# Prefix state of an HGRN2 layer: keys times token rows, and the value weights once at the end

**Trace summary.** How to read it: one execution, slowest core, us unless ns; L and a number is a source line. 1 busy time by engine, 2 the same in 40 slices (tenths; PEclk the granted TensorE clock), 3 DMA queues, 4 the chain that set the end, 5 groups by cost and what they waited for, 6 DMA issues and landing times.

```text
span 646.2 us, 10750 instructions; the slowest of 8 cores (640.4 to 646.2 us)
## 1 busy us (share of the span) xinstructions
PE 610.2 (94%) x4580; PEld 561.3 (87%) x4580; DVE 375.8 (58%) x528; ACT 336.4 (52%) x456; POOL 17.5 (3%) x35
## 2 busy tenths in 40 slices
PE   3698799999999999999999999999999999999994
PEld 3696688888788798998989997799999999999994
DVE  3583514354553632988978887346765756444356
ACT  3574734646565545756674654534654545333331
POOL 5000000000000000110000000000000000000000
PEclk9798899999999999999999999999999999999998
DMA  8687512222250300454256554544555364655611
GB/s 230 226 246 226 210 64 94 70 93 97 66 196 25 100 7 2 131 164 149 66 150 232 200 174 160 188 137 158 171 187 204 133 229 161 204 187 182 184 61 66
DMA packets 26495, 94.19 MB, mean 146 GB/s; under 512 B 3360, under 2 KB 4416, under 8 KB 25808
## 3 DMA queue, kind: packets, MB, share of 16 engines
q1 hardware_dynamic: 24416, 86.03, 40.1%
q0 software_dynamic: 2032, 7.47, 3.6%
HBM read 89.80 MB, written 3.69 MB: 145 GB/s over the span
## 4 chain that ended last, share of the span: by engine, by line
PE 83%; DVE 7%; DMA 4%; ACT 3%; issue 1%; SPq 0%; DVEq 0%; ACTq 0%
PE ps L356 74%; DMA w_raw<-in_w_all 4%; PE ps L478 2%; PE ps L725 1%; PE ps L678 1%; PE ps L545 1%; DVE w_lo L1152 1%; PE ps L461 1%; ACT w_hi L791 0%; PE ps L462 0%; PE ps L470 0%; PE ps L469 0%; DVE res_lo L1149 0%; ACT L772 0%; ACT kk L878 0%
## 5 line engine op out<-in xcount | busy, mean ns | idle before, releaser
L1152 DVE TENSOR_TENSOR w_lo<-w_raw,w_hi 128x1024 fp32r<-128x1024 f32 x104 | 124.6, 1222 | 89.9 <-ACT w_hi L791 89.8
L356 PE MATMUL ps<-a_lo,w_hi 128*128 128x260 f32 (+1 forms) x512 | 148.2, 289 | 16.7 <-DVE w_lo L1152 13.8
L791 ACT CAST w_hi<-w_raw 128x1024 fp32r<-128x1024 f32 x104 | 106.8, 1047 | 90.5 <-PE ps L356 84.1
L356 PE MATMUL ps<-a_hi,w_hi 128*128 128x260 f32 (+1 forms) x512 | 146.1, 285 | 0.0
L356 PE MATMUL ps<-a_hi,w_lo 128*128 128x260 f32 (+1 forms) x512 | 146.0, 285 | 0.0
L356 PEld LDWEIGHTS ps<-a_lo,w_hi 128*128 128x128 f32 x512 | 98.0, 191 | 18.4 <-DVE w_lo L1152 14.1
L356 PEld LDWEIGHTS ps<-a_hi,w_lo 128*128 128x128 f32 x512 | 98.2, 192 | 0.1
L356 PEld LDWEIGHTS ps<-a_hi,w_hi 128*128 128x128 f32 x512 | 98.1, 192 | 0.0
L356 PE MATMUL ps<-res_lo,xh 128*128 128x512 f32 x224 | 90.3, 403 | 6.8 <-ACT vp L891 3.6
L356 PE MATMUL ps<-res_hi,xh 128*128 128x512 f32 x224 | 89.8, 401 | 0.0
L356 PE MATMUL ps<-res_hi,xl 128*128 128x512 f32 x224 | 89.7, 400 | 0.0
(11 more groups left out here) (294 smaller groups left out, 968.2 us busy)
## 6 DMA issues: line engine op xcount, KB each, us to landing
w_raw<-in_w_all SPq DMA_DIRECT2D x128, 512.0 KB, 4.6
xr<-in_x_pre_t SPq DMA_DIRECT2D x14, 512.0 KB, 4.1
xn<-in_x_pre SPq DMA_DIRECT2D x14, 512.0 KB, 4.5
x<-in_x_own_t SPq DMA_DIRECT2D x1, 1040.0 KB, 7.4
x<-in_mem_t SPq DMA_DIRECT2D x4, 256.0 KB, 9.3
out_mk<-mk_out POOLq DMA_DIRECT2D x2, 512.0 KB, 8.0
mem_again<-in_mem_t SPq DMA_DIRECT2D x1, 1024.0 KB, 7.6
mk<-out_mk POOLq DMA_DIRECT2D x1, 1024.0 KB, 8.9
```

Of the source, the lines that this page charges most:

```text
L356: m = nc.tensor.matmul(out, l, r, start=first and i == 0, stop=last and i == 2)
L791: m = nc.scalar.copy(hi, w_raw[:, n % RAW])
L1152: m = nc.vector.tensor_tensor(lo, raw, hi.bitcast(F32), ALU.subtract)
```

**Timings so far.**

- median of 3 runs: 647.39 us (646.88 to 648.52)
- the profiled execution's own time: 647.95 us
- its span on the slowest core (core 6): 646.2 us
- spans of all cores: 640.4 to 646.2 us
- PE, DVE, ACT busy: 610.2, 375.8, 336.4 us

**Task.**

```
hn = rmsnorm(x, g_mix);  z = hn @ w_in            # zq, zf, zi, zg, zu, zv: 512 columns each
f = lb + (1.0 - lb) * sigmoid(zf);  k = (1.0 - lb) * sigmoid(-zf);  v = zi
S_new = exp(b_last)[..., None] * S + einsum('bshk,bshv->bhkv', k * exp(b_last - b), v)   # b = cumsum(log f)
mem_n = rmsnorm(mem_prompt, g_mem);  mk = mem_n @ w_ck;  mv = mem_n @ w_cv
```

**Patch.** The state is the sum over chunks of kd transposed times (x W_i). It is now taken as (kd transposed times x) W_i: per chunk `keys_by_rows` multiplies the token rows of x, split, by `kd`, split, for eight 128-feature blocks (24 matmuls of 512 columns), and W_i is applied once, after the last chunk, with 32 float32 matmuls of 128 columns. Of the eight blocks three (HELD) stay in PSUM banks 3 to 5 over the whole prefix. Five (ADDED) are made for each pair of chunks in two alternating banks (`added_bank`), and DVE adds each into SBUF (`summed_up` into `acc`); block n waits until block n - 2 has been added. The rows of x take part in the split too (`rows_high`, `rows_low`), and kd as well (`keys_high`, the second half of `keys`). The token's RMS factor goes from vp into the keys. `project(i, 1)`, `values`, `state` are gone. The weights of zi are loaded and split later, in the ring, for the own tokens only, and raw once more (`w_i`, 1 MB).

The list of each engine is new. The program starts with zf of chunks 0 to 2, whose inputs come in four pieces each beside the four weight pairs of zf; memory keys ck0 and ck1 are made between chunks 5 and 6 and 7; then a loop over pairs j = 3 to 6. On PE:

```
+            def held_rows(i):
+                pe.wait_ge(S("rows_lo"), i + 1)
+                pe.wait_ge(S("kd_low"), i + 1)
+                for b in range(HELD):
+                    m = keys_by_rows(i, b, 3 + b, i == 0, i == CH - 1)
+                m.then_inc(S("held_done"), 1)
+            def added_rows(j):
+                for b in range(ADDED):
+                    n = ADDED * j + b
+                    if n >= 2:
+                        pe.wait_ge(S("acc_done"), n - 1)
...
+                    for i in (2 * j, 2 * j + 1):
+                        m = keys_by_rows(i, HELD + b, added_bank(n), i == 2 * j, i == 2 * j + 1)
+                    m.then_inc(S("added_done"), 1)
...
+            for p in range(4):
+                pe.wait_ge(S("w_lo"), p + 1)
+                for i in range(3):
+                    pe.wait_ge(S("ramp_lo"), 2 * p + 1 + i // 2)
...
+            project(3)
+            project(4, range(4))
+            suffix(0)
+            project(4, range(4, 7))
+            whole(0)
+            suffix(1)
+            project(4, range(7, 8))
+            held_rows(0)
+            whole(1)
+            held_rows(1)
+            added_rows(0)
+            project(5, range(4))
+            suffix(2)
+            project(5, range(4, 8))
+            whole(2)
+            suffix(3)
+            pe.wait_ge(S("acc_done"), ADDED)
+            memory_keys(0, range(2))
+            whole(3)
+            memory_keys(0, range(2, 4))
+            held_rows(2)
+            held_rows(3)
+            pe.wait_ge(S("mk_kept"), 1)
+            added_rows(1)
+            mem_sum()
+            for j in range(3, PAIRS_OF_CHUNKS):
+                project(2 * j, range(4))
+                suffix(2 * j - 2)
+                project(2 * j, range(4, 8))
...
+                whole(2 * j - 2)
+                suffix(2 * j - 1)
+                project(2 * j + 1, range(4))
+                whole(2 * j - 1)
+                project(2 * j + 1, range(4, 8))
...
+                held_rows(2 * j - 2)
+                held_rows(2 * j - 1)
...
+                added_rows(j - 1)
...
+            own_features("zf", ZF_BANKS, (0,))
             suffix(CH - 2)
...
+            held_rows(CH - 2)
+            held_rows(CH - 1)
+            pe.wait_ge(*made("zf"))
+            added_rows(PAIRS_OF_CHUNKS - 1)
+            pe.wait_ge(S("e_ready"), CH)
+            pe.wait_ge(S("held_kept"), 1)
+            features("zv", 0, a_hi, a_lo, part=range(1))
+            pe.wait_ge(S("w_i_in"), 16)
+            pe.wait_ge(S("acc_done"), PAIRS_OF_CHUNKS * ADDED)
+            for h in range(H):
+                c = slice(h * P, h * P + P)
+                for b in range(KD):
+                    left = held[:, b, c] if b < HELD else acc[:, b - HELD, c]
+                    m = nc.tensor.matmul(ps[:, 7, c], left, w_i[:, b, c], start=(b == 0), stop=(b == KD - 1))
+            m.then_inc(S("state_done"), 1)
+            features("zv", 0, a_hi, a_lo, part=range(1, 4))
...
-            pe.wait_ge(S("zv_out"), 1)
-            own_features("zi", range(4), range(4)).then_inc(S("own_done"), 1)
+            pe.wait_ge(*made("zv"))
+            features("zi", 0, a_hi, a_lo)
```

On DVE, in the loop over pairs:

```
+            def summed_up(j, blocks):
+                for b in blocks:
+                    n = ADDED * j + b
+                    dve.wait_ge(S("added_done"), n + 1)
+                    src, g = ps[:, added_bank(n), :], g_mix[:, HELD + b:HELD + b + 1]
...
+                        m = nc.vector.scalar_tensor_tensor(acc[:, b, :], src, g, acc[:, b, :], ALU.mult, ALU.add)
+                    m.then_inc(S("acc_done"), 1)
...
+                x_rstd(j)
+                gates(j)
...
+                summed_up(j - 1, range(0, 3))
+                logarithms(j)
+                summed_up(j - 1, range(3, ADDED))
+                if 2 * j + 3 < CH:
+                    x_low(2 * j + 3)
+                if j == 4:
+                    folded(yt[:], xo_squares[:], xo_squares[:], "xo_sq", 1, "xo_red")
+                rows_low(2 * j)
+                rows_low(2 * j + 1)
+                if j == 5:
+                    feed(FIRST["zv"] + 2)
+                    newton(var[:], y0[:], yt[:], rb[:], "first_guess", 2)
+                if j == 6:
+                    feed(FIRST["zq"])
```

More of the change, by code:

```diff
@@ L281, in _ @@
-            chunk(2)
             chunk(3)
+            chunk(4)
             chunk_rows(2)
-            sp.wait_ge(S("mem_lo"), KD)
-            sp.wait_ge(S("mem_sq"), 1)
-            sp.dma_start(x[:], I["x_own_t"]).then_inc(S("x_in"), 16)
[L288 to L295, removed]
+            chunk_rows(3)
@@ L355, in passes @@
                 for i, (l, r) in enumerate(((lhs[0], rhs[1]), (lhs[1], rhs[0]), (lhs[0], rhs[0]))):
-                    m = nc.tensor.matmul(out, l, r, start=first and i == 0, stop=last and i == 2)
+                    m = nc.tensor.matmul(out, l, r, start=first and i == 0, stop=last and i == 2, skip_group_check=True)
                 return m
@@ L471, in whole @@
                                  ).then_inc(S("whole_done"), 1)
-            def state(i):
-                pe.wait_ge(S("kd_ready"), i + 1)
-                pe.wait_ge(S("v_out"), i + 1)
-                for h in range(H):
-                    c = slice(h * P, h * P + P)
-                    m = nc.tensor.matmul(ps[:, 7, c], kd[:, i % 2, c], vp[:, i % 3, c], start=(i == 0 and h == 0),
-                                         stop=(i == CH - 1), skip_group_check=True)
-                m.then_inc(S("state_done"), 1)
@@ L482, in _, with keys_by_rows @@
[L482 to L499 removed]
+            def keys_by_rows(i, b, bank, first, last):
+                c = slice(b * P, b * P + P)
+                return passes(ps[:, bank, :], (x_rows[:, i % 4, 1, c], x_rows[:, i % 4, 0, c]), (kd_hi[:, i % 2, :], kd_lo[:, i % 2, :]),
+                              first, last)
@@ new lines, in _ @@
+            keys(1)
+            x_low(5)
+            gates(1)
+            summed_up(0, range(0, 1))
+            mem_low(0)
+            summed_up(0, range(1, 2))
+            mem_low(1)
+            logarithms(1)
+            summed_up(0, range(2, 3))
+            mem_low(2)
+            mem_low(3)
+            summed_up(0, range(3, ADDED))
+            feed(FIRST["ck0"] + 2)
+            keys(2)
+            feed(FIRST["ck0"] + 3)
+            keys(3)
+            feed(FIRST["ck1"])
+            folded(yt[:, 0:NM], mem_raw, mem_raw, "mem_sq", 1, "mem_red")
@@ new lines, in _ @@
+            x_rstd(2)
+            rows_low(2)
+            rows_low(3)
+            gates(2)
+            dve.wait_ge(*used("ck0"))
+            dve.wait_ge(S("mem_red"), 1)
+            nc.vector.tensor_copy(mem_raw[:, 0:4, :], ps[:, 6:8, :].rearrange("p b (a m) -> p (b a) m", m=NM)).then_inc(S("mk_kept"), 1)
+            x_low(6)
+            logarithms(2)
+            summed_up(1, range(0, 3))
+            x_low(7)
+            feed(FIRST["ck1"] + 1)
+            summed_up(1, range(3, ADDED))
```

711 lines of the change are left out of this document (397 added, 314 removed).

**Forecast.** PE was taken as the bound, busy 610.2 of 646.2 us, with idle time at the start. Terms -5.3 - 6.0 + 4.5 + 0.5 = -6.3 us gave 641.6, or 641.0 as median, range 635 to 647.5.

**After the run.** New time over old: 0.986, so faster.

The changed kernel takes 0.986 of the time of the kernel before (95% interval 0.984 to 0.988): 638.6 us (median of six) against 648.5 (median of eleven) in a last comparison on one chip, and 0.986 in the first one too. The forecast was 641.0, in a range of 635 to 647.5, with 0.77 on faster: the side and the range held, the size was 2.7 us short.

The account below looks back on a forecast made before the run.

Parts of the forecast that it names:

- Term 1: State matmuls on PE: 12.5 us leave the prefix loop and 7.1 us come at the end, -5.3 us.
- Term 2: Start up to the loop: PE loses 24.0 us to waits and hand-overs against 30.0 before, -6.0 us.
- my walk: From chunk 3 to the loop, tracing three engines' lists with known durations: 8.5 us of PE waits, 1.3 for hand-overs.
- the 30.0 us of the forecast: Kernel before, up to 101.64 us: PE time lost to waiting and a lower clock, beside 71.6 us of work.
- Term 3: Loop, j = 3 to 6: late gates and DVE work make PE wait, mainly in j = 5 and 6, +4.5 us.
- Term 4: Behind the loop: zi's weight splits come later and v_t waits for DVE, half absorbed, +0.5 us.
- The rival that the gates' chain holds: Loop slack and two late pairs turn out covered and chunk 3 comes at 29: -12.8, 634.6 us; chance 0.15.
- The start bound by transfers: Slower transfers bring chunk 3 at 36 to 37 us and PE's clock drops: adds 5.5, 646.5 us; chance 0.13.
- DVE and ACT as the bound of the loop: Loop: ACT-DVE handshakes cost each of six pairs 2 to 3 us, 654 us; chance 0.08.
- That the new order saves nothing at the start: Start gains nothing, the loop loses as in Term 3; only the state product gains otherwise: 647 us; chance 0.04.

Follow-up runs that it names:

- one-head run: Kernel before, with the prefix state of chunks 1 to 13 computed for head 0 alone, leaving out 39 of 56 state products; 0.990 of the kernel before.
- the new lists: Changed kernel with DVE's work for j = 4 to 6 reordered around the keys and RMS factor, PE's order kept; 633.6 us, 0.978 of the kernel before.
- the three single edits: a_rows_behind, a_gates_first and a_pe_between, each one reordering of the changed kernel's loop; 0.988, 0.989 and 0.989 of the kernel before.
- a_pe_between: Changed kernel, with PE doing half of the next projection between the second and third added block in j = 4 to 6; 0.989 of the kernel before.
- a_rows_behind: Changed kernel, with DVE splitting the token rows of j = 4 and 5 behind the next pair's keys; 0.988 of the kernel before.
- a_gates_first: Changed kernel, with ACT casting chunk 2j + 2 behind the gates of j and DVE splitting it after three addings; 0.989 of the kernel before.

**Why the prediction was right, and where it was wrong.**

**Term 1 was right in its size**, and the one-head run shows that PE's time is what counts. Beside it I had counted matmuls of the loop at 0.233 us each; they come at 0.228 to 0.230, and those of the memory keys at 0.118 in place of 0.121. That is 2.6 us that the forecast did not have. Why they are shorter no run here shows.

**Term 2 is the step that failed**: the mechanism held, its size did not, -9.6 us for -6.0. The forecast had the first matmul at 8 to 9 us and it came at 9.9; but PE went from chunk 2 to chunk 3 with no wait, at 29.2 us, where I took 31 from a range of 29 to 33: 12.4 lost for 14.2. Of the 12.4, 9.9 are the wait for the first matmul and the rest is the wider spacing behind it; PE never waited for a later piece. From there to the loop my walk found 8.5 us of waits and 1.3 for hand-overs, and 8.0 were lost: 5.6 in the waits that the trace names. The walk had the right places, chunk 4's split (0.8, measured 1.0), the added blocks of pair 0 (4.1, measured 3.3), mk_kept (0.9, measured 0.7), pair 1 (1.1, measured 0.6), and 1.2 us for the first exponential and low keys where the trace names none. It was too late nearly everywhere; that I gave each hand-over its full price in series may be why, and is not shown. The loop began at 91.2, not near 96.

Part of that term is the clock, which the 30.0 us of the forecast held in one sum with the waits. Up to the loop PE has no matmul under way for 21.6 us before and for 15.6 now, 6 us less; the other 3.7 are in stretches where it is busy and takes longer for the same work. On core 6 before the clock was 0.93 on average up to 101.6 us, in the changed kernel 1.00 up to 91.

And part lies in which core is read. The spans of the cores before and after:

```profile
core 0: 642.7 us, clock 0.995
...
core 6: 646.2 us, clock 0.985
core 7: 640.4 us, clock 0.991
```

```profile
core 0: 633.0 us, clock 0.996
core 1: 635.4 us, clock 0.993
```

Core 6, whose rows I read, was 3.5 us longer than core 0, and it was late from the start: the suffix of the first chunk began at 86.7 us there (and on core 2), at 82.6 on core 0 and at 81.8 on core 7. In the changed kernel the eight cores come to the suffix of the third chunk between 60.4 and 62.2 us. The time is the slowest core's, so a start that all cores leave together gains twice: 8.5 us in the median of the cores, 10.8 in the slowest. I had no term for this. The two late cores are those with the lowest clock up to 101.6 us, 0.93 and 0.95 (core 2), where the other six have 0.97 or 0.98. Core 6 and then core 0, before:

```profile
60.00:80.00 20.00, 16.33 (x56) 12.71 (x57) 11.55 (x23) 14.10 (x23) 0.00 (x0) 0.83 0.48 177
```

```profile
60.00:80.00 20.00, 15.95 (x68) 12.66 (x69) 10.60 (x21) 13.16 (x22) 0.00 (x0) 1.00 0.64 189
```

In the same busy time core 6 does 56 matmuls and core 0 does 68. It holds beyond this execution: over 30 executions of the kernel before, cores with a mean clock under 0.987 have a median span of 645.3 us and those with 0.992 or more 638.7, and in six of the changed kernel no core is under 0.992. The waits of the start differ between the cores too (up to 90 us the rows name 22.1 us on core 2 and 20.1 on core 0), so the clock is a part and not all of it.

**Term 3 held, +4.9 for +4.5**, and so did its two pairs: in j = 5 I expected 2.5 and found 2.1, in j = 6 2.4 and found 3.0, part of it for kd. Of the causes that the forecast named, the new lists moved the weight halves, a Newton step and the low half, and with them the row splits; the folding of the own tokens stayed where it was in j = 4, and the wait of j = 5 went all the same. DVE's load was added up wrong: 12.5 us and the seven operations and two splits named make 20, not 18 (measured 17.3, 19.7 and 22.0 in j = 4, 5 and 6), and ACT's come to 14, not 16 (measured 16.7 to 17.5). What the forecast did not see is that they sit on two links, so that none can be removed alone; the three single edits were forecast with the same blindness.

**Term 4** was +1.6 for +0.5. PE waits 1.5 us for v_t and 1.0 for a weight half of the own projections (0.2 and 1.0 before); the forecast had said that it would not wait for weights. W_i itself, which is 2 MB and not 1, landed 12.8 us after its issue and was not waited for.

The rival that the gates' chain holds (634.6 us) lost, since 4 us of waits were there. Its price for the start, -8.0, was nearer to the -9.6 than mine; the time was still nearer to 641.0. The start bound by transfers was half right: a megabyte ahead of the weights does cost 4.6 us, but chunk 3 did not come at 36, and the clock was granted at 1.00 up to the loop. DVE and ACT as the bound of the loop did not come: two pairs lose 2 to 3 us, not six; a forecast for a kernel in which keys cross four times a pair between the engines should still give it a chance, as 4 us hung on it. That the new order saves nothing at the start is out, as the start gave 9.6 us; that apart from the state product the gain is one of order alone holds.

**What to carry to other kernels.**

A wait of the bound engine names the last link of a chain; before moving that link, list all that the other engines do ahead of each hand-over of the chain, and move what has no reader soon. Freeing one of two links, or lending the bound engine work from a later place, carries the wait along. Read the granted clock beside the waits, as the same sum of waits can cost more in another order. At a start that waits for transfers, count the bytes ahead of the first matmul, and read the slowest core beside the others: part of the loss may be that core's alone.

**What the runs showed of the hardware.**

A wait of PE can cost more than its length. In a_pe_between cores 6 and 1 wait 3.1 us for kd near 188 us; core 6 is then granted 0.91 and 0.86 of the full clock in these 29 us, core 1 with the same wait keeps 1.00 (columns as above, the clock is third from the end):

```profile
178.00:190.00 12.00, 8.90 (x36) 6.98 (x35) 9.99 (x14) 4.47 (x7) 0.00 (x0) 0.91 0.50 175
190.00:207.00 17.00, 17.00 (x78) 14.24 (x77) 11.60 (x16) 12.97 (x20) 0.00 (x0) 0.86 0.00 1
```

```profile
178.00:190.00 12.00, 8.88 (x39) 6.95 (x38) 9.99 (x14) 4.47 (x7) 0.00 (x0) 1.00 0.57 172
190.00:207.00 17.00, 17.00 (x89) 14.53 (x89) 12.82 (x18) 13.48 (x21) 0.00 (x0) 1.00 0.01 3
```

The stretches with less than 1.00 are a mix of the two levels, 2.4 and 1.2 GHz: behind its wait core 6 starts its matmuls 0.43 us apart up to 194.4 and 0.23 apart from there on. On core 6 v_t is at 273.9, on core 1 at 271.5. The other two single edits have such stretches too on core 7: 0.90 in a_rows_behind in the stretch that holds a wait of 2.7 us for acc, 0.95 and 0.93 in a_gates_first around one of 1.9 us. In the changed kernel the waits of j = 5 and 6, of 1.7 us at most, leave the clock at 1.00 on all eight cores. One longer wait in place of two shorter ones can so cost 2 us more than the waits alone. As core 1 keeps the full clock behind the same wait, the length of a wait does not decide it by itself, and no run here shows what does.
